# A decoder step with its residual stream turned from features on partitions to tokens on partitions

**Profiler page.** The page is one execution under the profiler, slowest core; times in us unless marked ns, Lnnn a source line. Parts: engine busy times, 40 slices in busy tenths (PEclk is TensorE's granted clock), DMA queues, the critical chain, the costliest instruction groups (busy, mean ns, idle before and its releaser), DMA issues.

```text
span 2482.0 us, 43881 instructions
## 1 busy us (share of the span) xinstructions
PE 2419.5 (97%) x17572; PEld 2300.5 (93%) x17572; DVE 996.3 (40%) x1899; ACT 786.2 (32%) x1420; POOL 809.7 (33%) x440
## 2 busy tenths in 40 slices
PE   8999999999999999999999999999999999999997
PEld 8999999986557999999999999999999799999997
DVE  5322221787432733221263322116566665323223
ACT  5222222414332532222243222224422444222221
POOL 3333333230212143333314333331344223333331
PEclk9999999999998999999999999999999999999999
DMA  3222222231541122222222222222211422222222
GB/s 124 85 83 78 82 86 75 72 109 51 180 135 35 62 84 85 85 79 83 82 72 79 83 85 84 78 87 78 70 52 60 153 69 77 85 83 78 84 82 77
DMA packets 68648, 209.04 MB, mean 84 GB/s; under 512 B 8380, under 2 KB 21181, under 8 KB 68254
## 3 DMA queue, kind: packets, MB, share of 16 engines
q1 hardware_dynamic: 65438, 196.58, 25.4%
q0 software_dynamic: 3072, 10.49, 1.5%
HBM read 199.22 MB, written 7.82 MB: 83 GB/s over the span
## 4 chain that ended last, share of the span: by engine, by line
PE 88%; DVE 9%; ACT 1%; issue 1%; DMA 0%; POOL 0%; SPq 0%; DVEq 0%; ACTq 0%; POOLq 0%
PE psum L1585 26%; PE psum L1587 26%; PE psum L1586 25%; PE psum L1898 1%; DVE h L1046 1%; PE psum L1961 1%; PE psum L2043 1%; DVE y_ffn L1042 1%; DVE x_lo L1016 1%; DVE work L1037 1%; PE psum L1880 1%; DVE w_lo L1025 1%; PE psum L1834 1%; PE psum L1633 1%; PE psum L1903 1%
## 5 line engine op out<-in xcount | busy, mean ns | idle before, releaser
L908 POOL TENSOR_TENSOR w_lo<-raw,w_hi 128x1024 fp32r<-128x1024 f32 (+2 forms) x315 | 734.7, 2334 | 1416.0 <-ACT w_hi L544 1415.9
L1585 PE MATMUL psum<-x_hi,w_hi 128*128 128x288 f32 x3568 | 1073.8, 301 | 20.6 <-DVE x_lo L1016 17.9
L1587 PE MATMUL psum<-x_hi,w_lo 128*128 128x288 f32 x3568 | 1054.4, 296 | 0.0
L1586 PE MATMUL psum<-x_lo,w_hi 128*128 128x288 f32 x3568 | 1053.5, 295 | 0.0
L1585 PEld LDWEIGHTS psum<-x_hi,w_hi 128*128 128x128 f32 x3568 | 672.0, 188 | 37.7 <-DVE x_lo L1016 27.6
L1586 PEld LDWEIGHTS psum<-x_lo,w_hi 128*128 128x128 f32 x3568 | 672.3, 188 | 3.7
L1587 PEld LDWEIGHTS psum<-x_hi,w_lo 128*128 128x128 f32 x3568 | 671.9, 188 | 0.0
L544 ACT ACTIVATE w_hi<-raw 128x1024 fp32r<-128x1024 f32 (+2 forms) x331 | 341.4, 1033 | 787.7 <-DMA raw<-ffn_in 361.6
L1062 DVE TENSOR_TENSOR work<-psum,r_pre 128x288 f32<-128x288 f32 x352 | 160.1, 457 | 664.4 <-PE psum L1587 664.0
L1585 PE MATMUL psum<-gu_hi,w_hi 128*128 128x288 f32 x1408 | 415.6, 295 | 0.0
L1587 PE MATMUL psum<-gu_hi,w_lo 128*128 128x288 f32 x1408 | 414.8, 295 | 0.0
(11 more groups left out here) (264 smaller groups left out, 1854.3 us busy)
## 6 DMA issues: line engine op xcount, KB each, us to landing
raw<-ffn_in SPq DMA_DIRECT2D x176, 512.0 KB, 3.6
raw<-ffn_out SPq DMA_DIRECT2D x64, 448.0 KB, 3.3
raw<-ffn_out SPq DMA_DIRECT2D x32, 512.0 KB, 3.5
raw<-gla_in SPq DMA_DIRECT2D x25, 512.0 KB, 3.6
cache<-cache SPq DMA_DIRECT2D x64, 160.0 KB, 2.4
cache<-cache_r POOLq DMA_DIRECT2D x64, 160.0 KB, 2.7
raw<-mla_wo SPq DMA_DIRECT2D x8, 512.0 KB, 3.5
raw<-gla_wo SPq DMA_DIRECT2D x8, 512.0 KB, 3.5
```

The lines of the kernel that those rows point to most:

```text
L908: pool.tensor_tensor(w_lo[slot][:, 0:w], raw[slot][:, 0:w], w_hi[slot][:, 0:w].bitcast(F32), ALU.subtract).then_inc(s_lo, 1)
L1585: pe.matmul(out, wh, xh, start=start, stop=False)
L1586: pe.matmul(out, wh, xl, start=False, stop=False)
L1587: return pe.matmul(out, wl, xh, start=False, stop=stop)
```

**Old kernel.**

| | before |
|---|---|
| time, median of 3 runs | 2484.92 us |
| profiled execution: time | 2483.68 us |
| profiled execution: span | 2482.0 us |
| TensorE busy | 2419.5 us (97%) |
| weight loads busy | 2300.5 us (93%) |
| VectorE busy | 996.3 us (40%) |
| ScalarE busy | 786.2 us (32%) |
| GpSimd busy | 809.7 us (33%) |
| mean granted TensorE clock | 0.992 |
| chain that ended last | PE 88%, DVE 9%, ACT 1% |

**Reference program.**

```python
D_MODEL, D_FF, SEQ, DEC_BATCH, DEC_SEQ = 1024, 2816, 512, 8, 8

def rmsnorm(x, g):
    xf = x.astype(jnp.float32)
    y = xf * lax.rsqrt(jnp.mean(xf * xf, axis=-1, keepdims=True) + EPS)
    return (y * g.astype(jnp.float32)).astype(x.dtype)

def ffn_half(h, g_pre, g_post, w_in, w_out):
    a = rmsnorm(h, g_pre) @ w_in
    gate, up = jnp.split(a, 2, axis=-1)
    return h + FFN_RESID * rmsnorm((jax.nn.silu(gate) * up) @ w_out, g_post)

# one layer (the same for the prompt and the sample):
y = ffn_half(y, g[0], g[1], ffn_w_in[i, 0], ffn_w_out[i, 0])
y = y + rmsnorm(mixer(rmsnorm(y, g[2])) @ w_o, g[3])      # layer 0: latent attention, layer 1: gated linear attention
y = ffn_half(y, g[4], g[5], ffn_w_in[i, 1], ffn_w_out[i, 1])
```

**Modification.** The residual stream h now lies as five tiles of rows: four of 128 prompt tokens and one of the 64 sample tokens. In the output products the activations are stationary and 512 output columns of the weights move; the high and the low part of the sample tokens stand side by side as one stationary tile (x_s, gu_s), so that this tile takes two matmuls for three. Sums of squares are taken by ScalarE along the free axis (accum_out), the post-norm factor is a column per token and VectorE applies it while adding to h; the post gain is loaded as a row on all partitions. The last three weight blocks of an output product are worked tile by tile. For the next stage TensorE transposes the rows of h into banks 6 and 7, ScalarE and VectorE read x_hi and x_lo from there, and the pre-norm factors are put on a diagonal and spread over the partitions by a matmul with ones. The token halves of all other products become 256 and 320 wide. The weights of the output products are laid out anew. The core of the diff, by engine:

```diff
-HALF = TOK // 2
+TILES = 5
+HW = (2 * P, TOK - 2 * P)
+OUT_W = D_MODEL // 2
+ORDER = (0, 1, 4, 2, 3)
-OUT_SPLIT = (8, 7, 7)
+OUT_TAIL = 3
-        h = sb("h", [P, DT, TOK])
+        h = sb("h", [P, TILES, D_MODEL])
...
+            def y_square(b, t, half):
...
+                act.wait_ge(s_unit, y_unit(b, t, half) + 1)
+                if t < 4:
+                    act.activation(dst, y_bank(b, t, half), ACT.Square,
+                                   accum_out=y_ss[:, half, t:t + 1]).then_inc(s_ysq, 1)
...
+            def out_phase(st):
+                n0, nb, b = out_first[st], out_blocks[stages[st]], st + 1
+                n1 = n0 + 2 * nb
+                for n in range(n0 + 3, n0 + nb + 2):
+                    split(n)
+                for t in ORDER:
+                    y_square(b, t, 0)
+                for n in range(n0 + nb + 2, n1):
+                    split(n)
+                if b < n_st:
+                    split(n1)
+                for t in ORDER[0:3]:
+                    y_square(b, t, 1)
+                    y_root(b, t)
+                if b < n_st:
+                    high_pair(b)
+                y_square(b, 2, 1)
+                y_root(b, 2)
+                if b < n_st:
+                    high(b, 4, range(DT))
+                y_square(b, 3, 1)
+                y_root(b, 3)
+                if b == n_st:
+                    return
+                split(n1 + 1)
+                high(b, 2, range(DT))
+                for t in ORDER[0:4]:
+                    h_square(b, t)
+                high(b, 3, range(4))
+                split(n1 + 2)
+                high(b, 3, range(4, DT))
+                h_square(b, 3)
+                h_root(b)
+                split(n1 + 3)
...
+            def update(b, t):
+                r = y_r[0:rows_in(t), t:t + 1]
...
+                dve.reciprocal(r, r).then_inc(s_rst, 1)
...
+                for half, y in ((0, y_first(t)), (1, y_second(t))):
+                    dst = row(t)[:, half * OUT_W:(half + 1) * OUT_W]
+                    dve.scalar_tensor_tensor(out=dst, in0=y, scalar=r, in1=dst, op0=ALU.mult, op1=ALU.add).then_inc(s_hnew, 1)
+
+            def pre_factors(b):
...
+                for t in range(TILES):
+                    r = rows_in(t)
+                    dve.tensor_scalar(diag[0:r, t * P:t * P + r], ident[0:r, 0:r], h_r[0:r, t:t + 1], None,
+                                      ALU.mult).then_inc(s_diag, 1)
...
+            def out_phase(st):
+                b = st + 1
+                for t in ORDER:
+                    y_gain(b, t, 0)
+                dve.wait_ge(s_ysq, N_UP * (b - 1) + TILES)
+                y_biases(b)
+                for t in ORDER[0:3]:
+                    y_gain(b, t, 1)
+                    update(b, t)
+                if b < n_st:
+                    low_pair(b)
+                y_gain(b, 2, 1)
+                update(b, 2)
...
+                w_low(first_block[b] + 1)
+                low(b, 4, range(DT))
+                y_gain(b, 3, 1)
+                update(b, 3)
+                low(b, 2, range(DT))
+                low(b, 3, range(DT))
+                pre_factors(b)
+                r_ready(b, 0)
...
-            def stat(hf, squares):
-                pe.matmul(bank[6 + hf][:, 0:HALF], ones[:, :], acc[:, H[hf]], start=True, stop=False)
...
+            def turn_pair(b, i):
+                row_ready(b, 0)
+                row_ready(b, 1)
+                if i >= 2:
+                    pe.wait_ge(s_xlo, N_HI * b + 2 * (i - 2) + 2)
+                for k in (2 * i, 2 * i + 1):
+                    for t in range(2):
+                        c = (k % 2 * 2 + t) * P
+                        last = pe.transpose(bank[6 + i % 2][:, c:c + P], row(t)[:, k * P:(k + 1) * P], ident[:, :])
+                last.then_inc(s_turn, 1)
+
+            def turn_row(b, t):
+                row_ready(b, t)
+                r = rows_in(t)
+                for i in range(2 if t < 4 else 1):
+                    pe.wait_ge(s_xlo, N_HI * b + (6 if t == 4 else (8, 16)[i] if t == 2 else (20, 24)[i]))
+                    for j in range(4 if t < 4 else DT):
+                        k = 4 * i + j
+                        last = pe.transpose(bank[6 if t == 4 else 7 - i][:, j * r:(j + 1) * r], row(t)[:, k * P:(k + 1) * P],
+                                            ident[0:r, 0:r])
+                    last.then_inc(s_turn, 1)
+
+            def spread_factors(b, hf):
+                pe.wait_ge(s_diag, TILES * b + (2 if hf == 0 else TILES))
+                pe.wait_ge(s_xlo, N_HI * b + (28 if hf == 0 else N_HI))
+                lo, hi = (0, 2 * P) if hf == 0 else (2 * P, 4 * P)
+                last = pe.matmul(bank[7 - hf][:, 0:hi - lo], ones[:, :], diag[:, lo:hi], start=True, stop=True)
...
-                late = 3
                 for k in range(DT):
-                    pe.wait_ge(s_xlo, 2 * DT * st + k + 1)
+                    pe.wait_ge(s_xlo, N_HI * st + k + 1)
                     unit_k(0, 0, k)
...
-                    square_sum(0, k)
...
+                turn_row(st, 2)
+                for k in range(DT):
                     unit_k(1, 0, k)
+                    if k == 4:
+                        turn_row(st, 3)
                 for k in range(DT):
                     unit_k(2, 0, k)
                 for k in range(DT):
-                    pe.wait_ge(s_xlo, 2 * DT * st + DT + k + 1)
+                    pe.wait_ge(s_xlo, N_HI * st + 3 * DT + k + 1)
                     unit_k(0, 1, k)
                     unit_k(1, 1, k)
-                    square_sum(1, k)
+                    if k in (3, 5):
+                        spread_factors(st, k // 2 - 1)
                 for k in range(DT):
                     unit_k(2, 1, k)
+
+            def out_phase(st, x, ready=None):
+                def part(half, t, k):
...
+                    if t < 4:
+                        rows = slice(t * P, (t + 1) * P)
+                        last = three_rows(bank[u % RING], (xh[:, k, rows], xl[:, k, rows]), (wh, wl), start, stop)
+                    else:
+                        pe.matmul(bank[u % RING], xs[:, k, :], wh, start=start, stop=False)
+                        last = pe.matmul(bank[u % RING], xs[:, k, :], wl, start=False, stop=stop)
...
+                for half in range(2):
+                    for i in range(nb if half == 0 else nb - OUT_TAIL):
+                        pe.wait_ge(s_lo, n0 + half * nb + i + 1)
+                        for k in (2 * i, 2 * i + 1):
...
+                            for t in ORDER:
+                                last = part(half, t, k)
...
+                pe.wait_ge(s_lo, n0 + 2 * nb)
+                for t in ORDER:
+                    for i in range(2 * OUT_TAIL):
+                        last = part(1, t, 2 * (nb - OUT_TAIL) + i)
...
+                        if t == 2 and b < n_st:
+                            if i == 1:
+                                turn_pair(b, 0)
+                                turn_pair(b, 1)
+                            if i in (3, 5):
+                                turn_pair(b, (i + 1) // 2)
+                        if t == 3 and i == 2 and b < n_st:
+                            turn_row(b, 4)
```

More of the change, by code:

```diff
@@ L107, in hybrid_step @@
         work_at = at[0]
[L108 to L111, removed]
+        work = sb("work", [P, 4, HW[1]])
+        aux_at = at[0]
+        at[0] += TOK * 4
+        gains = sb("gains", [P, 6 * DT])
+        gain_s = sb("gain_s", [P, 6 * DT])
         ones = sb("ones", [P, P])
         ident = sb("ident", [P, P])
+        y_ss = sb("y_ss", [P, 2, TILES])
+        y_bias = sb("y_bias", [P, TILES])
+        y_r = sb("y_r", [P, TILES])
+        h_ss = sb("h_ss", [P, TILES])
+        h_r = sb("h_r", [P, TILES])
         eps_d, eps_q, eps_kv, one_c = (sb(n, [P, 1]) for n in ("eps_d", "eps_q", "eps_kv", "one_c"))
         tail_at = at[0]
-        y_ffn = sb("y_ffn", [P, DT, TOK], offset=x_at + DT * TOK * 4)
-        y_mix = sb("y_mix", [P, DT, TOK], offset=g_at)
-        W4 = TOK * 4
-        sq8 = sb("sq8", [P, DT, TOK], offset=g_at + DT * W4)
+        g_post = sb("g_post", [P, D_MODEL], offset=spare_at)
+        y_at = r_at + TOK * 4
+        y0 = [sb(f"y0_{t}", [P, OUT_W], offset=y_at + 4 * OUT_W * t if t < 4 else tail_at) for t in range(TILES)]
+        diag = sb("diag", [P, 4 * P + NEW], offset=y_at)
+        assert y_at + 16 * OUT_W <= aux_at + TOK * 4
+        W4 = TOK * 4
+        tmp_at = g_at + 24 * W4
+        junk = [sb(f"junk{i}", [P, D_MODEL], offset=tmp_at + 4 * D_MODEL * i) for i in range(2)]
+        y1 = [sb(f"y1_{i}", [P, OUT_W], offset=tmp_at + 8 * D_MODEL + 4 * OUT_W * i) for i in range(2)]
+        assert FT * SEQ * 4 <= 24 * W4 and 24 * W4 + 8 * D_MODEL + 8 * OUT_W <= (2 * FT - 2 * OUT_TAIL) * SEQ * 4
+        x_s = sb("x_s", [P, DT, 2 * NEW], F32R, offset=g_at + 32 * W4)
         qn = sb("qn", [P, HEADS, TOK], offset=g_at)
@@ L219, in hybrid_step @@
```

(197 more changed lines are left out.)

478 lines of the change are left out of this document (206 added, 272 removed).

**Outcome.** The edit cost 1.7% of the run time.

The changed kernel takes 2524.56 us (median of four runs, 2523.51 to 2525.19) beside 2482.39 us for the kernel before (median of four runs, the three of above and one more). The ratio is 1.0167, with a 95% interval of 1.0152 to 1.0182: slower by 42 us. The profiled execution has a span of 2522.4 us, 40.4 us more than before.

The account below looks back on a forecast made before the run. The prediction took TensorE, by its work and its waits at the joints, to bound the kernel: 11 + 25 + 5 - 6 = plus 35 us, 2520 us, rounded down to 2518 us for partly overlapping waits; range 2472 to 2552 us.

Parts of the forecast that it names:

- this order: At the joints: ScalarE splits the next stage's third weight block after four row squares, GpSimd needs 2.33 us, third unit waits.
- 25 us at five joints: At the joints: 9 us of TensorE lost at each against about 4 us before, 5 more each, plus 25 us.
- Plus 11 us for wider matmuls in the output products: Output products: a step goes from 24 matmuls, 3.17 us, to 14 of 512 columns, 3.22 us; 208 steps add 11 us.
- The exchange of sums of squares for transposes: Heads and tails: sums of about 32 us go; transposes of 27 us and factor-spreading products of 5 us come.
- Plus 5 us at the middle of the output products: Middle of each output product: TensorE waits about 1 us for a bank, plus 5 us in all.
- Minus 6 us at the end: Kernel end: 13.7 of the last 22 us lack TensorE; a last row tile with its own short tail saves 6 us.

**Why the prediction was right in its direction and range, and where its terms were off.**

The main cause of the slowdown is TensorE waiting at the five joints, the passages from one stage to the next, for the next stage's third weight block. The block's high part stands behind the squares of four rows in ScalarE's order, so GpSimd's low part comes late: 4.57 us of waiting at each joint, 22.8 us in all, and behind each wait matmuls at the lower clock (granted 0.66 in the 5 us behind the third). With that one step moved ahead of the squares the kernel took 2492.5 us for 2524.6 us, 32 us of the 42.

- **The prediction named this order** as what would decide the joints. It put 9 us of TensorE's time as lost at a joint, 4 us of them lost before as well, so 5 us more, 25 us at five joints. The term was too small in two ways. Of the 4 us only 1.3 us had been idle time, and the idle pieces at the third joint now add up to 9.15 us (1.79, 1.66, 0.81, 0.32 and 4.57 us): 7.9 us more, some 38 us at the five. And the clock was left out. Behind the 4.57 us gap most of the next 24 matmuls, of 256 columns, started 0.21 us apart in place of 0.12 us. They took 4.5 us at the third and fourth joint and 4.9 to 5.0 us at the other three, against 3.0 us where this gap is gone, near 9 us in all. The 22.8 us of waiting and these 9 us make up the 32 us that came back.
- **A second detour** was not in the prediction: VectorE waits for the second weight block's high part ahead of the sample tile's low parts, and TensorE's transposes wait for those. With the second block's low part alone made later, the stretches between joints 2 and 3, between 3 and 4 and behind joint 5 shrank by 0.6 to 0.9 us each, because other waits at the joint took up most of what was saved. Moved together with the first, it brought the kernel to 2485.3 us, level with the one before (ratio 1.0007, 0.9995 to 1.0019).
- **Plus 11 us for wider matmuls in the output products** failed. The prediction took 0.23 us between two 512-column matmuls from a stretch of mla. In the output products they came 0.227 us apart, so a step takes 3.18 us against 3.17 us, and 208 steps cost some 3 us (80 us held 606 / 24 = 25.2 steps before and 352 / 14 = 25.1 after). The columns grew from 6912 to 7168 a step, and the smaller number of matmuls pays for most of it: 288 columns took 132 ns, 512 columns 227 ns, or 0.42 ns per column and some 10 ns per matmul. The Trainium skill, page "TensorE: Matmul & The Clock Gate", section "Wait — 56ns, not 53.3ns?", has back-to-back matmuls start N / 2.4 GHz and about 2.5 ns apart, 215.7 ns at 512; the trace differs with 227 ns, and the measurement decides.
- **The exchange of sums of squares for transposes**, put at nought, gave some 10 us. From one start to the next, idle time left out, the sums held TensorE for 45 us before and not for 32 us: the prediction priced each of their records at 132 ns, and the 192 in the heads took 185 ns each. The transposes and the products that spread the factors held it for 35 us, near the 32 us predicted.
- **Plus 5 us at the middle of the output products**, for a bank, failed: waits for a bank came to 0.5 us in all, in gla. A wait that the prediction did not have came to 6.0 us in six stages, so the size was luck. It stands at the start of the tile-by-tile tail, which needs the low part of its last weight block from its first matmul on. In the four ffn stages (3.2 us) the load of that block landed late: ahead of the third joint at 1267.6 us, after ScalarE had been idle for 4.9 us, for a tail that then started at 1271.2 us. In mla and gla (2.8 us) ScalarE had first squared the first half's results, and GpSimd then made two low parts in a row.
- **Minus 6 us at the end**: the last output matmul used to start 15.2 us before the end and now starts 6.6 us before it, 8.6 us gained. Right in kind and a little small.
- **Two costs were not seen.** At the start the first product began at 17.16 us for 8.12 us, because x has to land in rows (10.04 us), be transposed, and be split from PSUM; the first stretch is 8 us longer. And in gla the output product waits 5.1 us for the last token tile: with activations stationary every contraction step needs all five token tiles, where the first half of the tokens used to start alone. That stage is 12.7 us longer, where the other three between joints are 6.3 to 7.9 us longer.

So 2518 us was near 2524.6 us partly by luck, since errors cancelled: the wide matmuls cost 8 us less than was put down and the exchange gave some 10 us, while the joints lost some 20 us more than was put down, idle time and clock together, and the start and gla cost some 13 us that were not in the sum. These pieces overlap in part and do not add up to the microsecond.

**What to carry to other kernels.**

When a joint gets more steps on the helper engines, write down the order of each engine's queue and ask of every step who waits for it first. Here a weight split that takes ScalarE 1 us stood behind 4 us of work that nobody needed yet, and it cost 32 us in five joints. Judge such a change by TensorE's idle time and by the record count in a window of the joint, not by its busy time, which here fell while the kernel slowed; and test the layout only after its order is right, since the same layout gave 2524.6 and 2485.3 us.

**What the runs showed of the hardware that was not expected.**

The clock fell at every joint that had a gap of 4.57 us. Windows of the changed kernel, before and behind 1310.66 us, where the matmuls of the third weight block start, and inside the same gap at the first joint:

```profile
1306.00:1311.00 5.00, 0.43 (x3) 0.34 (x3) 2.51 (x11) 4.97 (x16) 2.36 (x1) 1.00 0.00 0
1311.00:1316.00 5.00, 5.00 (x30) 5.00 (x29) 3.12 (x5) 1.91 (x2) 2.37 (x1) 0.66 0.00 0
...
465.00:467.00 2.00, 0.00 (x0) 0.00 (x0) 1.12 (x4) 1.97 (x7) 2.00 (x1) 0.50 0.00 0
```

The mean of 0.66 is a mixture of the two levels, 2.4 and 1.2 GHz: the matmuls start 0.12 us apart, then 0.21 us, then 0.12 us again. Here and at the fourth joint the drop began 0.6 to 0.9 us after TensorE had taken up work again; at the other three joints it began inside the gap, as the last row shows for the first. The shorter gaps of 1.79, 1.66 and 0.81 us at the same joints did not bring it about by themselves: with the third weight block moved they are still there, the 4.57 us gap is gone, and the granted clock stayed at 1.00 at all five joints. Whether the 4.57 us gap would do so without the shorter ones ahead of it was not tested.

The same 32 matmuls at the end of the attention ran at 1.2 GHz in the kernel before, in the changed one, in the one with the third block moved and in the one with both moves (7.06 us busy, granted clock 0.50), and partly at 2.4 GHz in the one with only the second block's low part moved (4.65 us). What decided this was not shown. The clock also differs between runs of one kernel: of the 19 runs of the kernel before, seven took 2476.8 to 2479.4 us at a mean granted clock of 0.995 or 0.996, and twelve 2483.6 to 2487.4 us at 0.991 to 0.994. A difference of a few us between two single runs can thus have nothing to do with the change.
